# Eight projection heads in front of the token loop of a two-layer decoder trunk, and more weight slots inside it

**Profile.** One profiled execution on the slowest core, in us unless ns is written; L12 is line 12 of the kernel. 1 busy time (PEld: TensorE's weight loads), 2 busy tenths in 40 slices (PEclk: granted clock), 3 DMA queues, 4 the chain that ended last, 5 costly groups with the idle time before them and its releaser, 6 DMA issues.

```text
span 369.6 us, 5585 instructions; the slowest of 8 cores (366.3 to 369.6 us)
## 1 busy us (share of the span) xinstructions
PE 343.1 (93%) x2158; PEld 297.8 (81%) x2158; DVE 271.9 (74%) x483; ACT 170.2 (46%) x225; POOL 1.1 (0%) x13
## 2 busy tenths in 40 slices
PE   8599999957999999999999988999999999998891
PEld 6488877746787888779788786999999999997670
DVE  1689997355969998799989898497479921067893
ACT  4555535223385838575848575703511000062851
POOL 1000000000000000000000000000000000000000
PEclk9899999996999999999999999999999999999998
DMA  5999999992599898759697999999999999999801
GB/s 150 326 323 324 335 297 338 323 282 111 125 302 328 275 299 244 259 165 288 183 285 202 287 330 337 335 338 301 321 335 337 340 315 320 328 313 304 265 1 59
DMA packets 29579, 100.98 MB, mean 273 GB/s; under 512 B 3424, under 2 KB 4592, under 8 KB 29552
## 3 DMA queue, kind: packets, MB, share of 16 engines
q1 hardware_dynamic: 29232, 99.57, 84.2%
q10 hardware_dynamic: 320, 1.06, 1.4%
HBM read 100.08 MB, written 0.53 MB: 272 GB/s over the span
## 4 chain that ended last, share of the span: by engine, by line
PE 47%; DVE 18%; DMA 17%; ACT 10%; issue 4%; SPq 1%; ACTq 0%; DVEq 0%
DMA w_raw<-in_xa_rest 10%; PE psum L1228 10%; PE psum L1313 8%; PE psum L1355 8%; DMA ring<-in_out 5%; PE psum L1206 5%; DVE ring L724 4%; PE psum L1368 4%; PE psum L1188 2%; DMA params<-in_params 2%; PE psum L1401 2%; PE psum L1403 2%; PE psum L1402 2%; PE psum L1189 2%; DVE M L835 2%
## 5 line engine op out<-in xcount | busy, mean ns | idle before, releaser
L1228 PEld LDWEIGHTS psum<-h_tail,ring 128*128 128x128 f32 x640 | 83.2, 191 | 9.7 <-issue 4.9
L1228 PE MATMUL psum<-h_tail,ring 128*128 128x143 f32 (+1 forms) x640 | 85.1, 288 | 1.9 <-DVE SIGB L858 1.1
L724 DVE SCALAR_TENSOR_TENSOR ring<-ring,c_row 128x1024 f32<-128x1024 f32 x38 | 45.4, 1218 | 0.0
L801 DVE SCALAR_TENSOR_TENSOR bufs<-bufs,params 128x1024 f32<-128x1024 f32 x24 | 30.7, 1280 | 0.4
L1206 PE MATMUL psum<-bufs,raw_g 128*128 128x512 f32 x64 | 29.5, 593 | 1.1 <-DVE bufs L801 1.1
L1188 PE MATMUL psum<-h_hi,w_hi 128*128 128x512 f32 x48 | 23.0, 480 | 6.7 <-DVE w_hi L912 5.9
L1190 PE MATMUL psum<-h_hi,w_hi 128*128 128x512 f32 x64 | 25.6, 400 | 0.0
L1088 DVE TENSOR_TENSOR ring_lo<-ring,w_hi 128x1024 fp32r<-128x1024 f32 x9 | 10.6, 1219 | 18.1 <-ACT w_hi L652 18.1
L605 ACT ACTIVATE bufs<-psum,params 128x1024 f32<-128x1024 f32 x8 | 8.9, 1116 | 31.4 <-PE psum L1206 31.4
L1144 PE MATMUL psum<-h_hi,ring_lo 128*128 128x512 f32 x64 | 17.5, 409 | 4.1 <-ACT ring_lo L520 3.9
L1206 PEld LDWEIGHTS psum<-bufs,raw_g 128*128 128x128 f32 x64 | 11.6, 190 | 11.2 <-issue 10.8
(11 more groups left out here) (183 smaller groups left out, 630.5 us busy)
## 6 DMA issues: line engine op xcount, KB each, us to landing
ring<-in_tok SPq DMA_DIRECT2D x40, 512.0 KB, 7.3
ring<-in_mod_late SPq DMA_DIRECT2D x22, 512.0 KB, 9.6
ring<-in_out SPq DMA_DIRECT2D x18, 512.0 KB, 18.9
ring<-in_mod_first SPq DMA_DIRECT2D x16, 512.0 KB, 17.7
more<-in_out SPq DMA_DIRECT2D x12, 512.0 KB, 21.1
ring<-in_pg SPq DMA_DIRECT2D x10, 512.0 KB, 19.2
h<-in_x SPq DMA_DIRECT2D x8, 512.0 KB, 15.9
ring<-in_xa_cols SPq DMA_DIRECT2D x8, 512.0 KB, 16.3
```

The source lines that it names most:

```text
L724: nc.vector.scalar_tensor_tensor(out=slot(unit), in0=slot(unit), scalar=1.0, in1=c_row[:, :], op0=ALU.mult, op1=ALU.mult, accum_out=mods[: ...
L801: nc.vector.scalar_tensor_tensor(out=XC[i % 2], in0=XA[i % XA_SLOTS][:, LEAD - back:LEAD - back + S], scalar=par("conv_w", (LEAD - back) * ...
L1228: ins_ = nc.tensor.matmul(psum[:, bank, 0:n], slot(unit)[:, k * P:(k + 1) * P], h_tail[:, k, ZN - n:], start=k == 0, stop=k == KB - 1)
```

**Starting point.**

| | before |
|---|---|
| device time, median of 3 runs | 371.2 us (370.5 to 386.22) |
| the profiled execution's own time | 371.39 us |
| its span on the slowest core (core 3) | 369.6 us |
| spans of the eight cores | 366.3 to 369.6 us |
| moved by DMA | 100.98 MB, mean 273 GB/s |

**Computes.**

```python
mod = silu(c) @ mod_w[layer] + mod_b[layer]
shift, scale, gate = split(mod, 3)
h = rmsnorm(x, norm_g[layer]) * (1 + scale) + shift
# layer 0
xa, ga, gb_post, gc_pre, v, gb = split(h @ w_in)           # 8 heads of 128 columns each
xc = causal_dwconv(xa, conv_w, conv_b)                     # 4 taps
r, i = sigmoid(xc @ w_a + b_a), sigmoid(xc @ w_x + b_x)    # per head, 128 x 128
a = exp(-8 * r * softplus(-lam))
ya = scan(a, sqrt(1 - a * a) * i * xc)                     # h[t] = a[t] * h[t-1] + u[t]
yb = gb_post * causal_dwconv(gc_pre * v, sc_conv_w)        # 3 taps
y = concatenate([ya * silu(ga), yb * silu(gb)]) @ w_out
x = x + gate * y
# layer 1
v, g = split(h @ pool_w_in)
y = (((window_mean(v) - v) @ w_grp + b_grp) * scale * silu(g)) @ pool_w_out
out = rmsnorm(x + gate * y)
```

**Change tried.** All 24 steps of heads 5 to 7 are put straight behind those of head 4, in front of the token loop, each with PSUM banks of its own turn. The first 13 late modulations and all eight shares of the shift move to VectorE's program in front of the loop. The tiles of heads 4 to 7 (`xa_late`) lie where ring slots 10 to 13 are, so the ring has 10 slots until the 13 extra ones join it at token unit 10, once all heads are done; slots 10 to 13 join at the thirteenth unit of the output projection. All token units use four PSUM banks (6, 7, 0, 1) in place of two. Eight further modulations stand between the output blocks, and the weights of heads 5 to 7 are loaded earlier. The diff, cut to its core:

```diff
@@ -44,17 +44,13 @@
-LATE_COUNTS = (2, 2, 2, 2, 3, 3, 2, 0)
-OUT_LATE = range(16, 24)
 FIRST_ORDER = (0, 1, 2, 3, 8, 4, 9, 5, 10, 6, 11, 7, 12, 13, 14, 15)
 LAST_ORDER = (3, 2, 0, 1)
-LATE_AT = {j: range(sum(LATE_COUNTS[:j]), sum(LATE_COUNTS[:j + 1])) for j in range(HEADS)}
-ROUND_AT = {1: 2, 3: 3}
-XR_AT = {(0, 4): 1, (1, 0): 2, (3, 2): 3}
-STEPS_AT = (4, 4, 4, 4, 3, 3, 2, 0)
-KEEP_AT = {1: 5, 3: 6}
+EARLY_LATE = 6
+HEAD_LATE = 13
+X1_LATE = 2 * KB
+GATES_BEHIND = {("tok", 20): 2, ("tok", 25): 3, ("tok", 30): 4, ("tok", 35): 5, ("out0", 0): 6, ("out0", 4): 7}
 REST = HEADS - AHEADS
-XA_SLOTS = 4
 WARM_FIRST, WARM = 6, 14
@@ -83,17 +79,15 @@
-    units = [("mod_first", k) for k in FIRST_ORDER] + [("xa_cols", i) for i in range(AHEADS)]
-    for j in range(HEADS):
-        units += [("tok", len(KINDS) * j + n) for n in range(4)]
-        units += [("mod_late", n) for n in LATE_AT[j]]
-        if j < REST:
-            units.append(("xa_cols", AHEADS + j))
-        units.append(("tok", len(KINDS) * j + 4))
+    units = [("mod_first", k) for k in FIRST_ORDER] + [("mod_late", n) for n in range(EARLY_LATE)]
+    units += [("xa_cols", i) for i in range(HEADS)] + [("mod_late", n) for n in range(EARLY_LATE, HEAD_LATE)]
+    units += [("tok", n) for n in range(len(KINDS) * HEADS)]
     for n in range(2 * KB):
         units.append(("out0", n))
-        if 4 <= n < 4 + len(OUT_LATE):
-            units.append(("mod_late", OUT_LATE[n - 4]))
+        if n < X1_LATE - HEAD_LATE:
+            units.append(("mod_late", HEAD_LATE + n))
+        if n >= KB:
+            units.append(("mod_late", X1_LATE + n - KB))
     for n in range(PB):
@@ -107,11 +101,11 @@
-    FIRST_MORE = AT["out0", 4]
+    FIRST_MORE = AT["tok", RING - AHEADS]
     SLOT_OF, USES, FORMER = [], [], []
...
     for n in range(len(UNITS)):
-        if n == 2 * KB + FIRST_RING:
+        if n == AT["out0", 12]:
             turns = [(m, 0, None) for m in range(FIRST_RING, RING)] + turns
@@ -127,7 +121,7 @@
     TOKEN_OPS = [(kind, j) for j in range(HEADS) for kind in KINDS]
-    TBANK = {op: 6 + n % 2 if op[1] < HEADS - 1 else (6, 7, 0, 1)[n % 4] for n, op in enumerate(TOKEN_OPS)}
+    TBANK = {op: (6, 7, 0, 1)[n % 4] for n, op in enumerate(TOKEN_OPS)}
     LAST_IN = {}
@@ -149,8 +143,13 @@
             ring_lo = sb("ring_lo", [P, RING, UNIT], F32R, rounded)
+            sb("beside_lo", [P, AHEADS * (XW - UNIT)], F32R, rounded)
             w_hi = sb("w_hi", [P, HI_SLOTS, UNIT], F32R, rounded)
+        with ExitStack() as passing:
+            sb("ring_first", [P, FIRST_RING, UNIT], F32, passing)
+            xa_late = sb("xa_late", [P, AHEADS * XW], F32, passing)
         ring = sb("ring", [P, RING, UNIT])
+        sb("beside", [P, AHEADS * (XW - UNIT)])
         w_raw = sb("w_raw", [P, HI_SLOTS, UNIT])
@@ -222,13 +221,13 @@
         w_first_hi = flat(ring_lo[:, FIRST_RING:RING, :]).rearrange("p (k n) -> p k n", k=KB)
-        shift_row = w_raw[:, 3, :]
-        XR_PLACE, XR_HI_PLACE = (4, 0, 2, 0), (None, 1, 4, 1)
+        shift_row = gate_row[:, :]
+        XR_LO_PLACE, XR_HI_PLACE = (4, 0, 2, 4), (None, 1, 3, None)
         def buf(n):
-            return bufs[:, XA_SLOTS * XW + n * S:XA_SLOTS * XW + (n + 1) * S]
-        XA = [bufs[:, n * XW:n * XW + LEAD + S] for n in range(XA_SLOTS)]
+            return bufs[:, AHEADS * XW + n * S:AHEADS * XW + (n + 1) * S]
+        XA = [(bufs, xa_late)[n // AHEADS][:, n % AHEADS * XW:n % AHEADS * XW + LEAD + S] for n in range(HEADS)]
         XC, R, A, G = [buf(0), buf(1)], buf(2), A_[:, :], gate_row[:, :]
@@ -386,13 +384,13 @@
         def xw_hi(i):
-            return w_hi[:, XR_HI_PLACE[i], :] if i else xr_hi[:, :]
+            return xr_hi[:, :] if XR_HI_PLACE[i] is None else w_hi[:, XR_HI_PLACE[i], :]
         def xw_lo(i):
-            return w_hi[:, XR_PLACE[i], :]
+            return w_hi[:, XR_LO_PLACE[i], :]
         def xr(i):
-            return w_raw[:, XR_PLACE[i], :]
+            return XC[1] if i == 1 else w_raw[:, XR_LO_PLACE[i], :]
@@ -424,8 +422,8 @@
             def xr_load(i):
-                if i:
-                    sp.wait_ge(xa_full, DONE[AHEADS + 1] if i == 3 else AHEADS)
+                if i >= 2:
+                    sp.wait_ge(xa_full, DONE[AHEADS] if i == 3 else AHEADS)
                 sp.dma_start(xr(i), ins["xa_rest"][i]).then_inc(xr_in[i], 16)
@@ -437,7 +435,7 @@
                 elif SLOT_OF[n] >= FIRST_RING:
-                    sp.wait_ge(xa_full, AHEADS)
+                    sp.wait_ge(tap_done, LEAD * HEADS)
                 width = ins[kind].shape[2]
@@ -449,13 +447,16 @@
                     xr_load(0)
+                    xr_load(1)
                     sp.dma_start(masks[:, :], ins["masks"]).then_inc(masks_in, 16)
...
                     gate_load(1)
-                if kind == "tok" and divmod(at, len(KINDS)) in XR_AT:
-                    xr_load(XR_AT[divmod(at, len(KINDS))])
-                if kind == "tok" and at % len(KINDS) == 0 and at // len(KINDS) >= 2:
-                    gate_load(at // len(KINDS))
+                if unit == ("xa_cols", 3):
+                    xr_load(2)
+                if unit == ("xa_cols", HEADS - 1):
+                    xr_load(3)
+                if unit in GATES_BEHIND:
+                    gate_load(GATES_BEHIND[unit])
                 if unit == ("grp", PB // 2 - 1):
@@ -481,8 +482,6 @@
                                     pattern=[[-1, P]], channel_multiplier=1).then_inc(consts, 1)
-            for n in range(XA_SLOTS):
-                nc.gpsimd.memset(XA[n][:, 0:LEAD], 0.0).then_inc(leads_set, 1)
@@ -508,10 +507,8 @@
                 act.wait_ge(*xr_landed(i))
-                if i == 2:
-                    act.wait_ge(xa_full, DONE[AHEADS])
-                if i == 3:
-                    act.wait_ge(xa_full, DONE[AHEADS + 1])
+                if i:
+                    act.wait_ge(xa_full, AHEADS if i < 3 else DONE[AHEADS])
                 nc.scalar.activation(xw_hi(i), xr(i), ACT.Copy).then_inc(xw_hi_ready, 1)
@@ -557,6 +554,7 @@
             send_turned(0, shift_out)
+            round_head(1)
             act.wait_ge(shift_out, 16)
@@ -571,16 +569,19 @@
                 act.wait_ge(edges_set, i + 1)
-                nc.scalar.activation(XA[i % XA_SLOTS][:, 0:LEAD], mask("drop_x", LEAD), ACT.Copy,
+                if i == 1:
+                    act.wait_ge(xw_lo_ready, 2)
+                nc.scalar.activation(XA[i][:, 0:LEAD], mask("drop_x", LEAD), ACT.Copy,
                                      scale=xa_const[:, i:i + 1])
...
                     act.wait_ge(gx_ready, i - 1)
-                nc.scalar.activation(XC[i % 2], XA[i % XA_SLOTS][:, LEAD:], ACT.Identity,
+                nc.scalar.activation(XC[i % 2], XA[i][:, LEAD:], ACT.Identity,
                                      scale=par("conv_w", LEAD * HEADS + i), bias=par("conv_b", i))\
...
-            round_head(1)
+            round_head(2)
+            round_head(3)
             convolve(0)
@@ -596,9 +597,6 @@
                 nc.scalar.activation(SIGA[:, :], psum[:, TBANK["ga", j], 0:TN], ACT.Sigmoid).then_inc(siga_ready, 1)
-                if j in ROUND_AT:
-                    round_head(ROUND_AT[j])
                 act.wait_ge(r_full, j + 1)
@@ -613,6 +611,8 @@
                     act.wait_ge(scan_done, j)
+                else:
+                    act.wait_ge(mod_used, MOD_ORDER.index(("xa_cols", HEADS - 1)) + 1)
                 nc.scalar.activation(G, banks(4), ACT.Sigmoid, bias=par("b_x", j)).then_inc(i_ready, 1)
@@ -739,11 +739,8 @@
                 dve.wait_ge(xa_full, DONE[i])
-                if i >= AHEADS:
-                    dve.wait_ge(tap_done, LEAD * (i - AHEADS + 1))
-                    dve.wait_ge(conv0_ready, i - AHEADS + 1)
-                bank = 2 * i if i < AHEADS else REST_BANK[i > AHEADS]
-                nc.vector.tensor_tensor(XA[i % XA_SLOTS][:, LEAD:], banks(bank), rstd_row[:, :], ALU.mult)\
+                bank = 2 * i if i < AHEADS else REST_BANK[i - AHEADS]
+                nc.vector.tensor_tensor(XA[i][:, LEAD:], banks(bank), rstd_row[:, :], ALU.mult)\
                   .then_inc(xa_kept, 1)
@@ -798,7 +795,7 @@
                     dve.wait_ge(tap_done, (CONV - 1) * i + n)
-                nc.vector.scalar_tensor_tensor(out=XC[i % 2], in0=XA[i % XA_SLOTS][:, LEAD - back:LEAD - back + S],
+                nc.vector.scalar_tensor_tensor(out=XC[i % 2], in0=XA[i][:, LEAD - back:LEAD - back + S],
                                                scalar=par("conv_w", (LEAD - back) * HEADS + i), in1=XC[i % 2],
@@ -940,8 +937,10 @@
             diagonals(rs0[:, 1, :])
+            for n in range(4):
+                late_modulation(n)
+            head_rest(1)
             dve.wait_ge(row_kept, 1)
-            dve.wait_ge(leads_set, XA_SLOTS)
             dve.wait_ge(tail_in, 16)
@@ -954,29 +953,42 @@
             nc.vector.tensor_scalar(halo, halo, mask("live", 1), None, ALU.mult).then_inc(h_tail_kept, 1)
```

(72 more changed lines are left out.)

**Predicted.** The prediction took TensorE and a chain through the other engines to hold the token loop before, the chain alone after: 371.2 + 8.3 (front and loop) - 3 (last projection's idle time) = 376.5 us, range 370 to 383 us.

**Outcome.** The edit cost 5.6% of the run time.

| | before | after |
|---|---|---|
| device time, median | 371.2 us | 392.2 us |
| ratio, with its 95% interval | | 1.056 [1.050, 1.062], slower |
| the profiled execution's own time | 371.39 us | 391.89 us |
| its span on the slowest core | 369.6 us | 390.1 us (core 7) |
| mean granted clock, by core | 0.974 to 0.985 | 0.902 to 0.913 |

Which chip ran the first comparison is not known. A median is over all timed executions of a kernel, while a ratio leaves out those in which one die ran slower than the other.

What follows compares the result with a forecast made beforehand.

Steps and rivals of the forecast that it cites:

- the head steps taken out of the loop: Token loop and its front: output projection starts at 238.7 us against 230.4 before, a loss of 8.3 us.
- The front: Before the token loop: 24 moved steps of 1.38 us take 33.2 us, so the first token unit starts at 110.4 us.
- The loop: Token loop turns: the chain sets 16.8 us a turn against 14.3 us of TensorE, so TensorE idles.
- The half clock: Token loop, slower case: lower granted clock behind new idle time; 1 us more in eight turns gives about 384 us; slower 0.29.
- The tail: Behind the loop: TensorE nearly full until 330 us, work unchanged; only the last projection's idle time can shrink, 3 us counted.
- the early slots: Last projection: they let the DMA run ahead and give back idle time of 1.5 and 1.4 us, counted as 3 us.

**Why the prediction was wrong.**

The forecast was 376.5 us, range 370 to 383 us, no more than 2% from the kernel before; the changed kernel took 392.2 us, 1.056 times the kernel before, and in a later comparison without the long stretch at 0.81 it took 386.4 us, 1.043 times. The main cause is the one that the forecast named, the head steps taken out of the loop, which cost 10.0 us where the forecast had 8.3 us. Two further costs were missed: the part behind the loop lost 3.0 us where 3 us were to be given back, and in the first comparison alone a granted clock of 0.81 added some 5.5 us.

- The front: 24 steps moved ahead of the loop were to start it 33.2 us later. The first token unit went from 76.9 to 109.4 us (medians of eight cores), 32.5 us. Right.
- The loop: turns were forecast at 16.8 us, set by the chain through tanh, gate, convolution, exp, sqrt, last tap and scan, and measured at 17.0 us (the first one 17.5 us, the last one 16.8 us). From the first token unit to the output projection the loop went from 152.5 to 130.0 us. So 32.5 us were added in front and 22.5 us won, **a net loss of 10.0 us, which is the main cause** (the forecast had 8.3 us). Of the 22.5 us, 11.9 us lie between the first token unit and the first gate products (19.8 us, now 7.9 us): three steps, and the old stall for the weights of head 5, 5.9 us of idle time and half clock behind it, which is gone. Another 11.4 us lie in the seven turns behind, and 0.8 us are lost at the end of the loop. In the middle turns four steps of 5.5 us together had cost 2.3 us (gate products 19.3 us apart, now 17.0 us), as they filled time in which TensorE waits for the chain; now it idles there for up to 3.5 us a turn. One head's steps taken back into the first four turns won nothing (first token unit 7.7 us earlier, loop 7.7 us longer, 385.7 us in all). The loss lay at its beginning, 8.1 us up to the second gate products; that kernel also had two PSUM banks for the token units and fewer slots there, and how much of the loss is the steps' own stays open.
- The half clock: the forecast saw a lower clock behind the new idle time as the way to a time of 384 us. It came, 0.50 for 3.4 to 6.8 us in at most every second turn of a core, but the gate products kept their 17.0 us from turn to turn. With spare products filling the gap the loop took 129.2 us, and without them 129.1 us on six cores and 132.0 us on the two where the half clock fell on the last turn; the ratio was 1.042 in place of 1.043. Where the chain sets the turn, slower gate products disappear in it.
- The tail: this is the step that failed. The forecast took the work behind the loop as unchanged and let the early slots give back the last projection's idle time, 3 us. TensorE's work there is unchanged, but the change moves modulations on VectorE. The early slots are needed (with them joined late the kernel took 396.0 us against 386.4 us), as the change leaves the ring with 10 slots in place of 14 without them. But a slot helps only once it is freed: eleven modulations now stand behind the last scan and between the output blocks, where eight stood behind the scan before, and VectorE frees their slots from 252 us on. The second `pv` unit needs the first of these slots, SyncE issues in the program's order and waited 9.8 us for it, and the DMA moved 228 GB/s between 240 and 260 us, 168 GB/s in the second half of it, where it moved 340 and 298 GB/s in the kernel before. From the output projection to the end the changed kernel takes 141.5 us and the kernel before 138.5 us: 3.0 us lost, not won.
- The DMA behind the tail: the last weights land 17.9 us later than before (368.2 us against 350.3 us). The 17.5 us that the kernel before left between them and its end shrink to 12.7 us, and each variant traced on the later chip ends 12.7 or 12.8 us behind its last weights: the DMA sets the end. With seven of the eleven modulations taken into the turns of the loop (spare products filling TensorE's gap in both kernels) that part went from 142.2 to 136.2 us, the last weights landed 6.0 us earlier, and the ratio went from 1.042 to 1.020. 136.2 us is 2.3 us less than the kernel before needs, about what the forecast expected; whether the early slots bring this is not shown, as that kernel also has only four modulations left behind the loop.
- The clock of 0.81 in the first comparison: not foreseen, and not explained. It took the output projection and the first half of the pooling projection from 62.6 to 74.6 us; 4.8 us came back in the rest. The time differs by some 5.5 us (391.9 us, the median of the three executions that agree, and 386.4 us). Mean clocks of 0.90 to 0.91 on every core in three executions of the first comparison say that it was in each of them; in none of the four of the later comparison was it there, all with 0.956 to 0.984; on another chip the kernel before had 0.88 to 0.92 in most executions and took 395.4 us. That the changed kernel invites it is possible, as the kernel before ran beside it at 370.5 and 371.2 us in the first comparison. The idle time, the dense products ahead of it and the full DMA at its end do not bring it by themselves: in the later comparison all were there without it, and in the first one a core (core 3) had the 0.81 with no half clock ahead of it in the loop. What does stays open.

In the sum of spans without the 0.81: 10.0 us by the loop and its front, 3.0 us behind it, 13.0 us in all (380.9 us against 367.9 us, which is the kernel before as profiled in the first comparison; on the later chip it had 366.6 us over six executions). The forecast had 8.3 - 3 = 5.3 us. The range ended at 383 us, 3.4 us below even the later time: it made room for a slower turn and none for a tail that loses.

The Trainium skill, TensorE: Matmul & The Clock Gate, Part 1, knows a third level beside 1.2 and 2.4 GHz: a current limiter that takes a whole die to 13/16 of the clock, 81.2%, when several of its cores run dense matmuls, and holds it while the load lasts. The level agrees with the 0.81 here. Its holding does not: the clock was back at 1.00 from 322 us on with TensorE fully busy, and nearly full work of all eight cores ran at 1.00 from 20 us to about 145 us.

**What to carry to other kernels.**

Work that stands in a loop as filling for another engine's chain costs its full length when it is taken out, and wins back only what the turn shrinks by; read the turn without filling (here 17.0 us) and TensorE's own sum in it (14.3 us) before moving it, and count the first turns apart (here 14.0 us between the first two pairs of gate products, and 17.0 us between the later ones). A deeper ring helps only as far as its oldest slot is freed: with transfers issued in order, one unit whose user comes late in its program stops all behind it, so place such a unit's use, not only its load. And where time is to be "given back", show not only the idle time that could shrink (here 2.9 us in the last projection) but that what should fill it comes earlier; here the last weights came later.

**What the runs showed of the hardware.**

Half clock follows idle time, though not each time: behind 3.46 to 3.48 us without a product, eight gate instructions took 5.18 to 6.75 us in place of 3.67 us, at a granted 0.50 for 3.4 to 6.8 us. In the later comparison this followed 21 of 29 such idle times of the changed kernel's eight cores; behind the other eight, and behind each of 0.5 to 2.0 us, the products took 3.67 us. The granted clock of 0.81 is not explained by the kernel alone: the same changed kernel had it from 161 to 322 us in one comparison, in none of four executions of a later one, and in short stretches on another chip, where the kernel before took 395.4 us in place of 371 us.
